# Inverse roots of the head norms as one power operation on GpSimd

## The chip, the cores and the metric

The kernel runs on one core of a Trainium2 chip. The core has TensorE (matrix products), VectorE and ScalarE (elementwise work), GpSimd (elementwise work and some DMA issues) and SyncE, which issues nearly all transfers. The metric is the device time of one execution in microseconds (us). In the profile TensorE is PE (its weight loads PEld), VectorE is DVE, ScalarE is ACT, GpSimd is POOL and SyncE is SP.

## The reference, cut to what matters

Two blocks of two layers each on a sequence of 256 rows of 1024 values, all in fp32. In the first block the first layer is causal differential attention (16 heads of 64), the second a dilated attention with three groups that share one set of keys and values. Each is followed by an MLP of width 4096. The second block has layers with a gated mixer, cross attention on a memory of 256 rows, and a gated MLP. What the change touches is the norm of each head of q and k ahead of the rotation, and the row norm of the memory:

```python
def rms_norm(x, gain):
    xf = x.astype(jnp.float32)
    y = xf * lax.rsqrt(jnp.mean(xf * xf, axis=-1, keepdims=True) + EPS)
    return (y * gain.astype(jnp.float32)).astype(x.dtype)

    q, k, v = jnp.split(h @ w_qkv, 3, axis=-1)
    q = apply_rope(rms_norm(q.reshape(B, S, 2 * H, D), q_gain), cos, sin)
    k = apply_rope(rms_norm(k.reshape(B, S, 2 * H, D), k_gain), cos, sin)
    ...
        mm = rmsnorm(mem, norm_mem[l])
        x = x + cross_attention(h, mm, xa_q[l], xa_k[l], xa_v[l], xa_o[l])
```

## The kernel before, in words

Every engine has its own queue of instructions, written out by hand, and semaphores join them: `mark(name, key)` names an event, `at(key)` is what another engine waits for, and `settle` lets an engine wait for its own instruction.

**Weights.** They come in 280 tiles of 1 MB (`tiles`), each 128 x 2048 values per partition row, into three buffers. ScalarE copies each tile to a rounded high half `whi` (L893), VectorE subtracts it from the raw tile to get the low half `wlo` (L1401, "the split"), and TensorE makes three products for each pair of blocks (high x high, high x low, low x high; L414 to L416). One tile of the ordinary form is 24 products. `tick()` in the queues of ScalarE and VectorE does the copy or the split of the tile that lies two ahead of the current one. A split waits in its queue behind all that stands before it.

**Units.** Attention is done in 8 units of 8 heads: units 0 and 1 (kind `a`) of the first layer, units 2 to 7 (kind `b`) of the second. A unit has three chunks of two tiles: q, k and v. ScalarE moves q and k out of PSUM to `qk_raw` and squares them (`sq`). On VectorE `heads_rms(i, s)` (s = 0 for q, 1 for k) sums the squares by head (L1467, 16 sums per partition) and calls `rsqrt`, the inverse root by an integer seed and three Newton steps: 12 operations on 16 elements, each waiting for the one before it (L1436 to L1444). GpSimd then rotates q or k with `rotate` in two halves (t = 0, 1) of five operations (L2024 to L2031); the last multiplies by the inverse roots `rqk`. TensorE turns the result (`unit_turn`, L384), computes scores (L480, L484), VectorE takes their maxima (L1482), ScalarE the exponentials (L973), and for kind `a` VectorE combines the two maps (`combine_a`, L1493 to L1502) before TensorE turns them (`turn_p`) and multiplies by the values.

**First attention.** The tiles of units 0 and 1, of the memory's keys and values and of the output run as slots n = 0 to 23. After tile n TensorE does `a_slot(n)`: for unit 0 the q turn in slot 6, the k turn in slot 7, scores in slots 8 to 11, `turn_p` in slots 10 to 13; for unit 1 the same from slot 11. VectorE does per slot, in this order: `combine_a`, the split of tile n + 2, maxima, and in slots 1, 3, 7 and 9 `heads_rms`. In slot 4 it computes the row norms of the memory with `rsqrt` (on 2 elements) and scales the memory by them (L1763); TensorE turns the memory in slots 11 and 12.

**Later units.** In `unit` the attention of the unit before is woven into the six tiles of the next one; the k turn of the unit before stands in the middle of the first tile. Unit 2 has no such work in its own tiles. After unit 5 GpSimd also weighs the group outputs (`group_outputs`, L2043 to L2050). The last unit is drained without tiles beside it (`drain_unit`), beginning with its k turn.

**Rope tables.** `tabs` holds, for each of 8 gains, cosine and sine times the gain. VectorE makes all 8 (L1723 to L1725) near the start, after the row norm of x; `a` units use tables 0 and 1, `b` units the other six.

Of the kernel before, what the change touches and what calls it, by code (L numbers as in the profile page):

```python
# [27 lines left out]
P = 128  # L28
EPS = 1e-6
# [69 lines left out]
def build(nc, a, a_c, out, known):  # L99

    S, D = a["x"].shape[1:]
    T = S // P
# [6 lines left out]
    with ctx:  # L109
# [3 lines left out]
        def sb(name, shape, dt=F32):  # L113
            return ctx.enter_context(nc.sbuf_tensor(name, shape, dt))
# [16 lines left out]
        rst = sb("rst", [P, 8])  # L131
        rqk = sb("rqk", [P, 2, T, 8])
        mx = sb("mx", [P, 8])
        WORK = 14208
        work = sb("work", [P, WORK])
        off = [0]
# [1254 lines left out]
        def _(dve):  # L1391
# [72 lines left out]
            def heads_rms(i, s):  # L1464
                for t in range(T):
                    dve.wait_ge(*at("sq", i, s, t))
                settle(dve, vec.tensor_reduce(st[:, 24:40].rearrange("p (t h) -> p t h", t=T),  # L1467
                                              sq.rearrange("p t (h d) -> p t h d", d=64), X, ALU.add),
                       "squares_read", "sq read", i, s)
                if i:  # L1470
                    dve.wait_ge(*at("rope", i - 1, s, T - 1))
                rsqrt(rqk[:, s].rearrange("p t h -> p (t h)"), st[:, 24:40], 16, 1.0 / 64, "rqk", i, s)

            def maxes(i, p):
                kind, g, half = units[i]
# [190 lines left out]
            def mlp(v, l):  # L1666
                G = FF // 512
                for j in range(G + 1):
                    if j == 0:
                        x_half(v, 1)  # L1670
                    if j < G:
                        tick()
                        tick()
                        for b in range(2):

                            if j:
                                dve.wait_ge(*at("up lo", v, j - 1, b))
                            dve.wait_ge(*at("acc free", c.ch, b))
                            vec.tensor_tensor(up_q[:, b, :], up_s[:, b, :], up_s[:, b, :], ALU.mult).then_inc(
                                *mark("relu_squared", ("up", v, j, b)))  # L1680
                        c.ch += 1
                        for b in range(2):
                            dve.wait_ge(*at("up hi", v, j, b))
                            k = 4 * (j % 2) + 2 * b
                            hi, lo = [h[:, k:k + 2, :].rearrange("p k s -> p (k s)") for h in hT[1]]
                            vec.tensor_tensor(lo, up_q[:, b, :], hi, ALU.subtract).then_inc(*mark("up_lo", ("up lo", v, j, b)))
                    if j == 1:
                        row_rms(v)
                        o = 2 * (v % 2)
                        dve.wait_ge(*at("rs", v))  # L1690
                        settle(dve, vec.tensor_tensor(st[:, 2:2 + T], rst[:, o:o + T], rst[:, o:o + T], ALU.mult),
                               "rsqrt_steps", "rs squared", v)
                    if j:
                        tick()
                    if 0 < j < G:
                        tick()
                down_to_x(v + 1, st[:, 2:2 + T])


            for u, n in ((0, N1), (1, N2)):  # L1700
                dve.wait_ge(*at("T", u))
# [16 lines left out]
            settle(dve, vec.tensor_reduce(lamt[:, 0:1], lamv[:, 0], X, ALU.add), "lambda_steps", "lam", 2)  # L1718
            vec.tensor_reduce(lamt[:, 1:2], lamv[:, 2], X, ALU.add).then_inc(*mark("lambda_steps", ("lam dots",)))
            row_rms(0)  # L1720
            for ti in range(2 + 2 * G3):
                g = gbc[:, ti]
                vec.tensor_tensor(tabs[:, 0, ti], cs[:, 0], bc(g, 1, T), ALU.mult)  # L1723
                vec.tensor_tensor(tabs[:, 1, ti, :, 0:32], cs[:, 1, :, 0:32], bc(g[:, 32:64], 1, T), ALU.mult)
                ins = vec.tensor_tensor(tabs[:, 1, ti, :, 32:64], cs[:, 1, :, 32:64], bc(g[:, 0:32], 1, T), ALU.mult)  # L1725
            ins.then_inc(*mark("tables_ready", ("tables",)))

            dve.wait_ge(*at("lam exps"))
            settle(dve, vec.tensor_tensor(lamt[:, 4:5], lamt[:, 3:4], lamt[:, 2:3], ALU.subtract), "lambda_steps", "lam", 3)
# [2 lines left out]
            for n in range(A_OUT):  # L1732
# [18 lines left out]
                for i in range(NA):  # L1751
                    if n == A_FROM[i] + 9:
                        norm_o(i)
                    if n == (A_FROM[0] + 11, A_MEM + 1)[i]:
                        c.tu = turned_at["o", i]
                        turn(4, hT[1], lambda k: gcol("sub", 0), 4 * i)
                if n == 4:
                    for t in range(T):
                        dve.wait_ge(*at("sumsq m", 0, t))
                    rsqrt(rst[:, 4:6], st[:, 4:6], T, 1.0 / D, "rs mem", 0)  # L1760
                    dve.wait_ge(*at("rs mem", 0))
                    for t in range(T):
                        ins = vec.tensor_scalar(memr[:, t, :], memr[:, t, :], rst[:, 4 + t:5 + t], None, ALU.mult)  # L1763
                    ins.then_inc(*mark("mem_scaled", ("mem scaled",)))
# [253 lines left out]
        def _(pool):  # L2018
# [31 lines left out]
                    g_.tensor_tensor(nat[:, t, cols], og[:, 0, t, cols], og[:, 2, t, cols], ALU.add).then_inc(  # L2050
                        *mark("grouped", ("o", 2, t)))

            pool.wait_ge(*at("tables"))
            for i in range(NU):
                kind, g, _h = units[i]
                for s in range(2):
                    ti = s if kind == "a" else 2 + G3 * s + g
                    for t in range(T):
                        if i or s or t:
                            pi, ps_, pt = (i, s, t - 1) if t else ((i, 0, T - 1) if s else (i - 1, 1, T - 1))  # L2060
                            pool.wait_ge(*at("rope", pi, ps_, pt))
                        pool.wait_ge(*at("sq", i, s, t))
                        pool.wait_ge(*at("rqk", i, s))
                        rotate(heads(qk_raw[s][:, t, :]), heads(rope_a), heads(rope_b), bc(tabs[:, 0, ti, t], 1, 8),
# [98 lines left out]
```

## Time and profile before

| | |
|---|---|
| median of 3 runs | 1848.86 us (1848.74 to 1849.14) |
| profiled execution, its time | 1850.4 us |
| its span, first to last instruction | 1848.1 us |
| matmuls (PE) busy | 1774.5 us, 96% |
| VectorE busy | 1115.4 us, 60% |
| ScalarE busy | 922.3 us, 50% |
| GpSimd busy | 281.1 us, 15% |
| mean granted TensorE clock | 0.991 |

The profile gives one execution. A wait of an engine is the idle time before an instruction, put down to the instruction on another engine that released it. Only the waits of an engine that has no other work to catch up with count for the end.

### The profile page before, as it was taken

What the parts mean: (1) busy time and instruction counts of PE and PEld (TensorE: products, weight loads), DVE (VectorE), ACT (ScalarE), POOL (GpSimd) and SP (SyncE); (2) the same over time, 40 slices, a digit from 0 to 9 for tenths busy, and PEclk for the clock granted to TensorE, in tenths of its full rate; (3) what the DMA queues carried; (4) which work ended last, traced back from release to release, by engine and by line L of the source; (5) the groups of instructions that cost most, each with busy time, mean ns of one, the idle gap of its engine ahead of it and who ended that gap; (6) DMA issues with size and microseconds to landing.
All of it is one profiled execution on the core that took longest, in us unless ns stands there. A gap on an engine that the chain in (4) does not pass through costs nothing.

```text
span 1848.1 us, 23334 instructions
## 1 busy us (share of the span) xinstructions
PE 1774.5 (96%) x9362; PEld 1496.7 (81%) x9362; DVE 1115.4 (60%) x1475; ACT 922.3 (50%) x1198; POOL 281.1 (15%) x212
## 2 busy tenths in 40 slices
PE   7879999997999999999999999999999999999997
PEld 6678899986888778999888887888888887878886
DVE  6767655575666566555547774655556747556554
ACT  6445544454556554444545455544455554554442
POOL 2620000026558661000120000000011000000000
PEclk9989999998999999999999999999999999999999
DMA  8325555553434423555554643555664454535551
GB/s 281 132 96 183 182 182 183 182 182 115 133 120 136 135 94 114 188 193 189 193 193 160 228 167 106 182 183 189 196 209 167 157 185 170 171 120 189 192 192 69
DMA packets 159322, 306.83 MB, mean 166 GB/s; under 512 B 5531, under 2 KB 53024, under 8 KB 158704
## 3 DMA queue, kind: packets, MB, share of 16 engines
q1 hardware_dynamic: 157792, 298.21, 48.3%
q0 software_dynamic: 1424, 7.14, 1.1%
q8 instruction: 74, 1.21, 0.3%
q14 instruction: 32, 0.26, 0.0%
HBM read 302.19 MB, written 3.15 MB: 165 GB/s over the span
## 4 chain that ended last, share of the span: by engine, by line
PE 81%; DVE 10%; ACT 4%; issue 2%; POOL 2%; DMA 0%; DVEq 0%; SPq 0%; ACTq 0%; POOLq 0%
PE ps L414 21%; PE ps L416 21%; PE ps L415 21%; PE ps L384 4%; PE ps L635 4%; PE ps L637 4%; PE ps L636 4%; DVE wlo L1401 4%; ACT whi L893 2%; ACT work L973 1%; DVE mx L1482 1%; PE ps L857 1%; PE ps L480 1%; DVE st L1467 1%; PE ps L831 1%
## 5 line engine op out<-in xcount | busy, mean ns | idle before, releaser
L1401 DVE TENSOR_TENSOR wlo<-raw,whi 128x2048 fp32r<-128x2048 f32 x280 | 653.6, 2339 | 486.4 <-ACT whi L893 486.0
L414 PE MATMUL ps<-whi,hT_hi 128*128 128x512 f32 x1968 | 780.4, 397 | 16.0 <-DVE wlo L1401 10.9
L416 PE MATMUL ps<-whi,hT_lo 128*128 128x512 f32 x1968 | 766.2, 389 | 0.0
L415 PE MATMUL ps<-wlo,hT_hi 128*128 128x512 f32 x1968 | 765.4, 389 | 0.0
L893 ACT ACTIVATE whi<-raw 128x2048 fp32r<-128x2048 f32 x280 | 535.8, 1914 | 376.8 <-PE ps L416 323.2
L414 PEld LDWEIGHTS ps<-whi,hT_hi 128*128 128x128 f32 x1968 | 371.7, 189 | 96.4 <-DVE wlo L1401 14.1
L416 PEld LDWEIGHTS ps<-whi,hT_lo 128*128 128x128 f32 x1968 | 370.9, 188 | 77.7
L415 PEld LDWEIGHTS ps<-wlo,hT_hi 128*128 128x128 f32 x1968 | 371.8, 189 | 71.2
L635 PE MATMUL ps<-hT_hi,whi 128*128 128x256 f32 x576 | 164.0, 285 | 0.1
L636 PE MATMUL ps<-hT_lo,whi 128*128 128x256 f32 x576 | 163.1, 283 | 0.0
L637 PE MATMUL ps<-hT_hi,wlo 128*128 128x256 f32 x576 | 163.1, 283 | 0.0
L2024 POOL TENSOR_TENSOR work<-work 128x512 f32<-128x512 f32 x32 | 72.6, 2269 | 364.8 <-DVE rqk L1444 363.5
L384 PE MATMUL ps<-ident,work 128*128 128x128 f32 (+1 forms) x530 | 77.8, 280 | 36.1 <-POOL work L2031 11.1
L635 PEld LDWEIGHTS ps<-hT_hi,whi 128*128 128x128 f32 x576 | 110.8, 192 | 1.1 <-issue 0.5
L636 PEld LDWEIGHTS ps<-hT_lo,whi 128*128 128x128 f32 x576 | 110.8, 192 | 0.5
L637 PEld LDWEIGHTS ps<-hT_hi,wlo 128*128 128x128 f32 x576 | 110.6, 192 | 0.0
L384 PEld LDWEIGHTS ps<-ident,work 128*128 128x128 f32 (+1 forms) x530 | 63.4, 144 | 52.0 <-POOL work L2031 11.7
L958 ACT ACTIVATE work<-ps,rst 128x512 f32<-128x512 f32 (+1 forms) x88 | 59.9, 682 | 91.1 <-PE ps L416 85.7
L973 ACT ACTIVATE work<-ps,work 128x256 f32<-128x256 f32 (+1 forms) x128 | 52.2, 422 | 79.8 <-DVE work L1484 79.8
L928 ACT ACTIVATE work<-ps 128x512 f32<-128x512 f32 (+1 forms) x92 | 50.0, 563 | 68.5 <-PE ps L384 68.5
L1417 DVE SCALAR_TENSOR_TENSOR hT_lo<-ps,gT,hT_hi 128x256 fp32r<-128x256 f32 x120 | 49.8, 477 | 55.8 <-ACT hT_hi L908 55.8
L908 ACT ACTIVATE hT_hi<-ps,gT 128x256 fp32r<-128x256 f32 x120 | 47.4, 478 | 41.2 <-PE ps L384 41.2
(175 smaller groups left out, 1226.6 us busy)
## 6 DMA issues: line engine op xcount, KB each, us to landing
raw<-in_w_in SPq DMA_DIRECT2D x46, 1024.0 KB, 5.1
raw<-in_w SPq DMA_DIRECT2D x88, 512.0 KB, 4.7
raw<-in_m_w_up SPq DMA_DIRECT2D x32, 1024.0 KB, 5.3
raw<-in_m_w_down SPq DMA_DIRECT2D x32, 1024.0 KB, 4.8
raw<-in_kv_w SPq DMA_DIRECT2D x24, 1024.0 KB, 5.1
raw<-in_w SPq DMA_DIRECT2D x22, 1024.0 KB, 4.9
raw<-in_a_w_qkv SPq DMA_DIRECT2D x12, 1024.0 KB, 6.6
raw<-in_b_w_q SPq DMA_DIRECT2D x12, 1024.0 KB, 5.1
```

Of the source, the lines that this page charges most:

```text
L384: ins = pe.transpose(ps[0:s.shape[1], TB + u % 2, j * P:j * P + n], s, ident[0:n, 0:n])
L414: pe.matmul(acc, xh, wh, start=start and k == 0, stop=False)
L415: pe.matmul(acc, xh, wl, start=False, stop=False)
L416: ins = pe.matmul(acc, xl, wh, start=False, stop=stop and k == kc - 1)
L635: pe.matmul(acc, wh, xh, start=k0 == k == nb % 2 == 0, stop=False)
L636: pe.matmul(acc, wh, xl, start=False, stop=False)
L637: ins = pe.matmul(acc, wl, xh, start=False, stop=k0 == 4 and k == 3 and nb % 2 == 1)
L893: sc.activation(whi[:, m % SPLIT, :], raw[:, m % RAW, :], CP).then_inc(*mark("hi_ready", ("hi", m)))
L958: ins = sc.activation(dst(t), ps[:, ACC + t, 0:n], fn, scale=scale)
L973: ins = sc.activation(prob(i, p, h)[:, a0:b0], ps[:, score_banks(i, p) + h, a0:b0], ACT.Exp, scale=SCALE, bias=mst[:, t, g, hh + h:hh + h ...
L1401: vec.tensor_tensor(wlo[:, m % SPLIT, :], raw[:, m % RAW, :], whi[:, m % SPLIT, :], ALU.subtract).then_inc(*mark("lo_ready", ("lo", m)))
L2024: g_.tensor_tensor(d_a, src, cos, ALU.mult)
```

## The change

The inverse root of a head norm leaves VectorE. VectorE only sums the squares; GpSimd computes mean plus epsilon (one multiply-add on 16 elements) and raises it to the power -0.5 (a second operation, whose exponent is a constant column `power`) ahead of the rotation. The sums now wait until GpSimd has read the ones before them. The memory norms of the first memory move on VectorE from slot 4 to slot 7, behind `heads_rms(1, 0)`. Two rope tables are made at the start, the six others in the first MLP, at its step j = 3.

```diff
+        power = sb("power", [P, 1])
...
             def heads_rms(i, s):
                 for t in range(T):
                     dve.wait_ge(*at("sq", i, s, t))
+                if i or s:
+                    dve.wait_ge(*(at("mean sq", i, 0) if s else at("mean sq", i - 1, 1)))
                 settle(dve, vec.tensor_reduce(st[:, 24:40].rearrange("p (t h) -> p t h", t=T),
                                               sq.rearrange("p t (h d) -> p t h d", d=64), X, ALU.add),
                        "squares_read", "sq read", i, s)
-                if i:
-                    dve.wait_ge(*at("rope", i - 1, s, T - 1))
-                rsqrt(rqk[:, s].rearrange("p t h -> p (t h)"), st[:, 24:40], 16, 1.0 / 64, "rqk", i, s)
...
+                    if l == 0 and j == 3:
+                        rope_tables(2, 2 + 2 * G3)
...
+            def rope_tables(first, last):
+
+                for ti in range(first, last):
+                    g = gbc[:, ti]
+                    vec.tensor_tensor(tabs[:, 0, ti], cs[:, 0], bc(g, 1, T), ALU.mult)
+                    vec.tensor_tensor(tabs[:, 1, ti, :, 0:32], cs[:, 1, :, 0:32], bc(g[:, 32:64], 1, T), ALU.mult)
+                    ins = vec.tensor_tensor(tabs[:, 1, ti, :, 32:64], cs[:, 1, :, 32:64], bc(g[:, 0:32], 1, T), ALU.mult)
+                ins.then_inc(*mark("tables_ready", ("tables", first)))
...
             row_rms(0)
-            for ti in range(2 + 2 * G3):
...
-            ins.then_inc(*mark("tables_ready", ("tables",)))
+            rope_tables(0, 2)
...
-                if n == 4:
+                if n == 7:
                     for t in range(T):
                         dve.wait_ge(*at("sumsq m", 0, t))
                     rsqrt(rst[:, 4:6], st[:, 4:6], T, 1.0 / D, "rs mem", 0)
...
-            pool.wait_ge(*at("tables"))
+            settle(pool, g_.memset(power[:], -0.5), "power_set", "power")
+            pool.wait_ge(*at("tables", 0))
             for i in range(NU):
+                if i == NA:
+                    pool.wait_ge(*at("tables", 2))
                 kind, g, _h = units[i]
                 for s in range(2):
                     ti = s if kind == "a" else 2 + G3 * s + g
+                    if i or s:
+                        pool.wait_ge(*(at("rope", i, 0, T - 1) if s else at("rope", i - 1, 1, T - 1)))
+                    pool.wait_ge(*at("sq read", i, s))
+                    rr = rqk[:, s].rearrange("p t h -> p (t h)")
+                    settle(pool, g_.tensor_scalar(rr, st[:, 24:40], 1.0 / 64, EPS, ALU.mult, ALU.add), "mean_squares", "mean sq", i, s)
+                    g_.tensor_tensor(rr, rr, power[:].to_broadcast([P, 16]), ALU.pow).then_inc(*mark("head_scales", ("rqk", i, s)))
                     for t in range(T):
```

## Rows read from the trace of the kernel before

**Rows 1.** The page, busy time of each engine over the span.
```profile
PE 1774.5 (96%) x9362; PEld 1496.7 (81%) x9362; DVE 1115.4 (60%) x1475; ACT 922.3 (50%) x1198; POOL 281.1 (15%) x212
```
**Rows 2.** Waits of TensorE over the span: us in total, times, longest.
```profile
PE ps L384 <- POOL work L2031: 11.1, 2, 9.8
PE ps L414 <- DVE wlo L1401: 10.9, 4, 6.7
PE ps L384 <- DVE work L1502: 7.0, 2, 6.1
...
PE ps L384 <- ACT work L973: 1.7, 2, 1.3
```
**Rows 3.** Windows: start:end, us, busy PE, PEld, DVE, ACT, POOL, then PEclk, DMA.
```profile
22.00:51.00 29.00, 29.00 (x129) 24.01 (x128) 26.06 (x63) 17.81 (x19) 14.10 (x11) 1.00 0.63 217
...
59.70:66.40 6.70, 0.02 (x2) 0.01 (x1) 6.59 (x7) 2.49 (x3) 3.73 (x4) 0.72 0.00 0
66.40:70.00 3.60, 3.60 (x10) 2.89 (x11) 3.60 (x2) 0.00 (x0) 0.00 (x0) 0.57 0.68 202
...
192.00:394.00 202.00, 201.88 (x1267) 182.93 (x1267) 115.60 (x110) 96.29 (x92) 0.00 (x0) 1.00 0.55 183
...
427.30:437.20 9.90, 0.08 (x1) 0.00 (x0) 1.67 (x1) 0.00 (x0) 9.47 (x8) 0.70 0.64 217
```
**Rows 4.** Timeline of VectorE and TensorE, slots 1 to 7: start us, length us.
```profile
31.77 1.22 DVE L1467 TENSOR_REDUCE st<-work 128x16 f32<-128x1024 f32 x1 [0.26 <-ACT work L1172]
...
42.65 1.22 DVE L1467 TENSOR_REDUCE st<-work 128x16 f32<-128x1024 f32 x1 [1.65 <-ACT work L1172]
...
50.64 0.18 DVE L1444 SCALAR_TENSOR_TENSOR rqk<-nw 128x16 f32<-128x16 f32 x1
...
53.07 0.50 PE L414 MATMUL ps<-whi,hT_hi 128*128 128x512 f32 x1 [1.41 <-DVE wlo L1401]
...
61.04 3.10 DVE L1763 TENSOR_SCALAR wide<-wide,rst 128x1024 f32<-128x1024 f32 x2
```
**Rows 5.** Timeline of VectorE, slot 9: the head norm of (unit 1, k).
```profile
89.63 1.21 DVE L1467 TENSOR_REDUCE st<-work 128x16 f32<-128x1024 f32 x1
...
94.96 0.17 DVE L1444 SCALAR_TENSOR_TENSOR rqk<-nw 128x16 f32<-128x16 f32 x1
```
**Rows 6.** Timeline of VectorE, GpSimd and TensorE, end of the last unit.
```profile
663.32 1.21 DVE L1467 TENSOR_REDUCE st<-work 128x16 f32<-128x1024 f32 x1
...
667.21 3.30 POOL L2024 TENSOR_TENSOR work<-work 128x512 f32<-128x512 f32 x1 [2.70 <-DVE rqk L1444]
...
681.71 1.09 PE L384 MATMUL ps<-ident,work 128*128 128x128 f32 x8 [1.26 <-POOL work L2031]
```
**Rows 7.** Timeline of GpSimd, rotations of unit 0.
```profile
35.68 3.17 POOL L2024 TENSOR_TENSOR work<-work 128x512 f32<-128x512 f32 x1 [35.23 <-DVE rqk L1444]
...
44.89 1.31 POOL L2024 TENSOR_TENSOR work<-work 128x512 f32<-128x512 f32 x1
46.16 0.74 POOL L2025 TENSOR_TENSOR work<-work 128x256 f32<-128x256 f32 x1
...
62.21 1.38 POOL L2031 TENSOR_TENSOR work<-work,rqk 128x512 f32<-128x512 f32 x1
```
**Rows 8.** Timeline of ScalarE, the high halves of tiles 6 and 7.
```profile
42.45 1.91 ACT L893 ACTIVATE whi<-raw 128x2048 fp32r<-128x2048 f32 x1
46.32 1.92 ACT L893 ACTIVATE whi<-raw 128x2048 fp32r<-128x2048 f32 x1 [1.97 <-PE ps L416]
```
**Rows 9.** Group of VectorE instructions, a rope table: busy us, mean ns of one.
```profile
L1723 DVE TENSOR_TENSOR work<-cs,work 128x128 f32<-128x128 f32 x8 | 2.3, 286 | 0.0
```
**Rows 10.** Timeline of VectorE and GpSimd, unit 2.
```profile
402.10 1.21 DVE L1467 TENSOR_REDUCE st<-work 128x16 f32<-128x1024 f32 x1
...
420.90 3.18 POOL L2024 TENSOR_TENSOR work<-work 128x512 f32<-128x512 f32 x1 [0.41 <-DVE rqk L1444]
```
**Rows 11.** The page, DMA queues: packets, MB, share.
```profile
q8 instruction: 74, 1.21, 0.3%
```

More of the change, by code:

```diff
@@ L1720, in _ @@
             row_rms(0)
-            for ti in range(2 + 2 * G3):
[L1722 to L1725, printed above, removed]
-            ins.then_inc(*mark("tables_ready", ("tables",)))
+            rope_tables(0, 2)
             dve.wait_ge(*at("lam exps"))
@@ L2057, in _ @@
                     ti = s if kind == "a" else 2 + G3 * s + g
+                    if i or s:
[4 more added lines that the diff above has]
+                    g_.tensor_tensor(rr, rr, power[:].to_broadcast([P, 16]), ALU.pow).then_inc(*mark("head_scales", ("rqk", i, s)))
                     for t in range(T):
-                        if i or s or t:
-                            pi, ps_, pt = (i, s, t - 1) if t else ((i, 0, T - 1) if s else (i - 1, 1, T - 1))
-                            pool.wait_ge(*at("rope", pi, ps_, pt))
+                        if t:
+                            pool.wait_ge(*at("rope", i, s, t - 1))
                         pool.wait_ge(*at("sq", i, s, t))
```

## The prediction

> **What bounds the kernel now.** First the page's busy times: the matmuls fill 96% of the span, VectorE 60%, ScalarE 50%, GpSimd 15% [rows 1]. So the time is TensorE's own work plus the places where it stands still, and an operation taken from VectorE is worth only what it does to those places. The waits of TensorE come next [rows 2]: 11.1 us on the last multiply of the rotation on GpSimd (L2031), 10.9 us on the low halves of weight tiles (L1401), 7.0 us on `combine_a` (L1502), 1.7 us on the exponentials of two head pairs (L973). The windows [rows 3] show what follows a long wait: TensorE had been idle for the 6.7 us up to 66.4, and the 3.6 us after that ran at a granted clock of 0.57, mostly the 1.2 GHz level, which costs about 1.6 us more.
>
> Three places carry the waits. **Place A**, 51 to 117 us (slots 6 to 11 of the first attention). VectorE is the queue that is late: the head norm of (unit 0, k) is reduced from 42.65 to 43.9 and its inverse root ends at 50.8, 12 tiny operations that take 6.9 us because GpSimd is rotating at the same time; then one weight split, for which TensorE waits 1.41 us until 53.07, then the memory norm of slot 4 (its root from 53.0 to 61.0, the scaling 3.1 us), and only then the split that tile 7 needs [rows 4]. Later the root of (unit 1, k), 90.85 to 95.1, stands ahead of `combine_a` [rows 5], on which TensorE waits 6.1 of those 7.0 us, and VectorE is then busy without a break to the turn of the memory. **Place B**, 427.3 to 437.2: the k rotation of the first `b` unit; nothing precedes it in TensorE's queue, 9.9 us idle [rows 3]. **Place C**, the last unit: 1.26 us on the same rotation, which began when the root of the last head norm ended [rows 6].
>
> **What an instruction on GpSimd costs, and how the two engines hinder each other.** A rotation multiply of 128x512 takes 1.31 us undisturbed, of 128x256 0.74 us [rows 7]. The line through both is 0.17 us + 2.2 ns per element, so 16 elements cost 0.21 us. The same multiply takes 3.17 us when a weight split is running on VectorE [rows 7]: each split (2.3 us) that meets GpSimd at work costs it about 2.0 us, and GpSimd's operations likewise stretch VectorE's tiny ones. The Trainium skill (SBUF — State Buffer, Who interferes with whom) says that a VectorE instruction with two SBUF inputs blocks a GpSimd one that reads SBUF, and that a reduction never does; the trace agrees (3.17 against 1.31 us). By that rule the two new operations on GpSimd can be blocked too, and the reduce that stays on VectorE cannot.
>
> **The change, part by part.** Per head norm (16 of them) VectorE loses 12 operations, 2.5 us undisturbed (reduce over at 664.5, rotation at 667.2 [rows 6]) and 4.2 to 6.9 us beside GpSimd. GpSimd gains two: a multiply-add on 16 elements, 0.2 us, and a power on 16 elements. With two hand-overs of 0.1 us I call all that P. No row shows a power. From below it can't be less than the multiply, 0.2 us: P = 0.6. From above I take the 12 Newton operations done on GpSimd, 12 x (0.21 + 0.08) = 3.5 us: P = 3.9. It is one instruction that reads its data once, so I take 1.3 us, between the two and about one 512-element multiply: **P = 1.7**. The GPSIMD Engine Reference of the Trainium skill (Engine selection) advises VectorE for elementwise work, at about twice the speed; no row here prices a power on either.
>
> *Place A.* The chain on GpSimd now starts at the first reduce (over at 33.0 us [rows 4], where the rotation began at 35.68 [rows 7]) and is without a gap: four half rotations of 5.3 us (21.2), 2P, and the splits that meet it. TensorE no longer waits at 51.5 and 59.7: the split of tile 6 no longer stands behind the root (weight copy ready at 44.4, split done about 47.7 behind one rotation step), that of tile 7, copied by 48.2, is ready at 50.7 [rows 8]. A tile is 24 products of 0.225 us, 5.4 us, by the window in which TensorE never waits [rows 3]; a turn of 8 transposes is 0.9. So tile 6 runs from 51.6, the q turn follows at 57.0, tile 7 runs 57.9 to 63.3 and then needs (unit 0, k) rotated. Before, that was done at 63.6 [rows 7] with three splits in the way; now six lie in the way, since VectorE and TensorE are not held: 33.0 + 21.2 + 3.4 + 6 x 2.0 = 69.6. So the 6.7 us stall on the split becomes a 6.3 us stall on the rotation: turn at 69.6, tile 8 over at 69.6 + 0.9 + 5.4 + 1.6 (low clock) = 77.5, where it was 66.4 + 1.6 + 5.4 + 0.9 + 5.4 = 79.7. The memory norm in slot 7 starts after the reduce of (unit 1, q), about 66.4, beside GpSimd, so 8 + 3 us, to 78; the split of tile 10 to 80.5; the first maxima of the scores, which stood at 81.3, at 80.5. Gain so far 0.8 us. Then the root of (unit 1, k) is gone between its reduce and `combine_a`: 4.2 us. VectorE's unbroken chain up to 113 us keeps its length, so the low clock that goes after 100.7 gives nothing more: TensorE waits for VectorE there. Its slots 12 on move with it. **Place A: 4.8 us gained.** It is 5 to 7 for P = 0.6. For P = 3.9 tile 8 ends 2.1 us later than before and the gain is about 2.
>
> *Slot 4 to 7.* The memory norm needs to be done by the turn in slot 11 (110 us); 78 us is ahead of that. Behind it queue the split of tile 10 and the maxima, priced above. No DMA moves.
>
> *Rope tables.* Six of eight sets leave the start: 6 x 3 operations, at most 18 x 0.29 = 5.2 us [rows 9] and, as the sets followed each other every 0.47 us, 2.8 us. The split behind them was done before tile 2 wanted it, so nothing is gained there. In the first MLP, VectorE is busy 115.6 of 202 us and TensorE 201.9 [rows 3]; splits are two tiles (11 us) ahead, so the 2.8 us cost nothing. Without that cover they would cost 2.8.
>
> *Place B.* GpSimd is the chain from the reduce of (unit 2, q), over at 403.3, to the end of the second rotation: 403.3 + 21.2 + 2P + 5 splits x 2.0 = 434.5 + 2P. Before it was 406.0 + 21.2 + 10 = 437.2, as measured; the root on VectorE for k was hidden under the q rotation (rotation of k from 420.9, right behind that of q; reduce of q from 402.1 [rows 10]). So break-even is P = 1.35; at 1.7 it ends at 437.9: **0.7 us lost**, 1.5 us gained at P = 0.6, 5.1 lost at 3.9. The order of splits can move this by one.
>
> *Unit 6.* The root of (unit 6, q) runs beside the group outputs, so it is long, and holds a split and the next maxima; the exponentials behind them are what TensorE waits for, 1.7 us in two waits [rows 2]. They go: **1.6 us gained**. In units 3 to 5 the k rotation ended 2.8 us ahead of its turn (485.2 against 488.0 in unit 3), and P instead of 2.6 us only adds to that.
>
> *Place C.* Reduce over at 664.5, GpSimd free at the same time; the rotation starts 2.6 - P earlier: **0.9 us gained**, 1.26 at P = 0.6 and 1.3 lost at 3.9.
>
> **Sum:** 4.8 - 0.7 + 1.6 + 0.9 = 6.6 us. The profiled execution took 1850.4 us with a span of 1848.1; 6.6 less is 1843.8. The median of the runs shown is 1848.86, 1.5 us under it, so the forecast is **1842.3 us**. At P = 0.6: 6 + 1.5 + 1.6 + 1.3 = 10.4, 1838.5. At 3.9: 2 - 5.1 + 1.6 - 1.3 = -2.8, 1851.7. One us of P costs about 4 us.
>
> **Rivals.**
> 1. *The power is dear and the new wait takes the place of the old.* P of 2.5 to 4: the rotations come late at B and C as much as VectorE is relieved at A, 1846 to 1852. For it: GpSimd does each operation in a loop of its own, 2.2 ns per element for a plain multiply. Against: 16 elements are few.
> 2. *The other side: the power takes over 5 us.* One mechanism, the k rotation of the first `b` unit and that of every later one come after their turn. The slack of units 3 to 5, 2.8 us, grows to 5.4 - P and is gone at P = 5.4. At P = 6: B loses 9.3, A about 2, C 3.4, unit 6 gains 1.6, the steady units 3 to 6 lose 0.6 each: some 15 us, 1864. It decides from P = 3.2, where the sum is nil, and from 4.1 the kernel is measurably slower.
> 3. *The first power fetches its code.* The instruction queue moves 1.21 MB in 74 packets during the run [rows 11], so code is fetched while the kernel runs. A load at 33 us stands in the chain of place A alone; with 6 us of it the first stall ends at 75.6, A gains nothing or loses 1, and the rest stays: 1847 to 1848. The GPSIMD Engine Reference (Instruction dispatch) gives about 6 us for the first call of a freshly loaded function; no row shows whether power is one, so the case goes by the bound of one stall as long as the one there now (6.7 us).
> 4. *The stall at slot 7 doesn't come.* If splits and rotations pass each other more cheaply than 2.0 us each, TensorE runs on at 63.3 and place A gives the whole 6.7 + 1.6 + part of 6.1: 1836. Against it: the pattern of 3.17 beside 1.31 us.
>
> **Chances and range.** Forecast (P up to 2.4) 0.54; rival 1, 0.16; rival 2, 0.15; rival 3, 0.07; rival 4, 0.08. The range, with rival 4 in and the dearer half of rival 2 out, is 1836 to 1856; the forecast's own range is 1838 to 1846. A measurement of this kernel tells 0.2%, 3.7 us, from no change. Faster by more than that: 0.54 + 0.08, less the forecast's slow edge, 0.60; within it 0.24; slower 0.16.
>
> **What would show it.** The power's own row: under 2 us if I am right. No wait on L1401 near 60 us; in its place one of 4 to 8 us on L2031 near 63 to 70. The wait on L1502 near 95 reduced to 2 to 3 us. At 427 a wait on L2031 of 9 to 11 us. No wait on ScalarE's L973 near 605, none or 0.4 us at the last unit. VectorE busy some 40 to 60 us less, which by itself gives nothing. The forecast fails if the power is far from 1.3 us, or if the splits fall otherwise on GpSimd's chain than counted.

## The result, and the profile after

The kernel takes 1846.82 us after the change (median of 20 runs, 1844.72 to 1850.23), against 1850.24 us before (20 runs on the same chips, 1848.67 to 1852.45). The ratio is 0.9984 with an interval of 0.9978 to 0.9990: 0.16% faster, 3.0 us by the ratio and 3.4 by the medians, within what I had called no change (0.2%) and about half of the forecast 6.6 us of gain. The sign was right and the time lies in the range; the size of the gain is wrong.

The page of the kernel after: busy us by engine. VectorE is busy 57 us less and GpSimd 45 us more than in [rows 1].

```profile
PE 1779.7 (96%) x9362; PEld 1500.6 (81%) x9362; DVE 1058.4 (57%) x1283; ACT 923.2 (50%) x1198; POOL 326.5 (18%) x245
```

The groups of GpSimd after, one row per operation: busy us, mean ns of one, then idle time before them. The first is the price that no row of before could give.

```profile
L2072 POOL TENSOR_TENSOR rqk<-rqk,power 128x16 f32<-128x16 f32 x16 | 46.5, 2909 | 1.3
...
L2071 POOL TENSOR_SCALAR rqk<-st 128x16 f32<-128x16 f32 x16 | 7.3, 456 | 319.5 <-DVE st L1470 319.1
```

The waits of TensorE after (total, times, longest). All lines have moved down: L384, L414, L1401 and L2031 of [rows 2] are L385, L415, L1402 and L2037 here.

```profile
PE ps L385 <- POOL work L2037: 21.7, 5, 8.9
...
PE ps L415 <- DVE wlo L1402: 2.0, 1, 2.0
...
PE ps L385 <- DVE work L1502: 0.9, 1, 0.9
```

Waits on the splits fell from 10.9 us to 2.0, those on `combine_a` from 7.0 to 0.9, and waits on GpSimd's rotation rose from 11.1 us in two to 21.7 in five. The timeline of TensorE after has the five, and (104.06) the wait of the turn right behind the memory's, until VectorE has made the memory's low halves:

```profile
68.05 1.97 PE L385 MATMUL ps<-ident,work 128*128 128x128 f32 x8 [5.54 <-POOL work L2037]
...
104.06 0.52 PE L385 MATMUL ps<-ident,work 128*128 128x128 f32 x3 [3.91 <-DVE hT_lo L1418]
...
414.49 1.27 PE L385 MATMUL ps<-ident,work 128*128 128x128 f32 x8 [2.40 <-POOL work L2037]
...
430.21 1.97 PE L385 MATMUL ps<-ident,work 128*128 128x128 f32 x8 [8.91 <-POOL work L2037]
...
631.04 1.97 PE L385 MATMUL ps<-ident,work 128*128 128x128 f32 x8 [3.56 <-POOL work L2037]
...
679.93 1.09 PE L385 MATMUL ps<-ident,work 128*128 128x128 f32 x8 [1.25 <-POOL work L2037]
```

The same points in the timeline of TensorE before, where [rows 6] doesn't have them (the q turn of unit 2, 421.20 before, has no wait); at 635.81 it does not wait:

```profile
73.38 1.03 PE L384 MATMUL ps<-ident,work 128*128 128x128 f32 x8
...
113.26 0.52 PE L384 MATMUL ps<-ident,work 128*128 128x128 f32 x3 [2.98 <-DVE hT_lo L1417]
...
437.22 1.97 PE L384 MATMUL ps<-ident,work 128*128 128x128 f32 x8 [9.84 <-POOL work L2031]
...
635.81 1.03 PE L384 MATMUL ps<-ident,work 128*128 128x128 f32 x8
```

These points are the same work in every kernel, so one can follow a gain along them. The first weight product starts at 15.3 to 16.8 us in the different profiles (it waits for transfers), so the table counts from there: 16.18 before, 16.42 after.

| us from the first weight product to | k turn, unit 0 | turn behind the memory's (end of A) | k turn, unit 2 (B) | k turn, unit 6 | k turn, last unit (C) |
|---|---|---|---|---|---|
| before | 57.20 | 97.08 | 421.04 | 619.63 | 665.53 |
| after | 51.63 | 87.64 | 413.79 | 614.62 | 663.51 |
| multiply for power | 50.51 | 89.30 | 412.00 | 609.97 | 654.57 |
| Newton everywhere | 52.97 | 97.58 | 421.68 | 619.58 | 665.47 |
| power, memory norm in slot 4 | 54.12 | 90.17 | 416.49 | 617.25 | 666.07 |
| power in units 0, 1 (first) | 52.43 | 87.34 | 411.93 | 611.85 | 657.76 |
| power in units 0, 1 (again) | 51.88 | 86.77 | 411.23 | 610.87 | 656.74 |
| power in all but unit 6 | 52.84 | 88.83 | 415.55 | 613.89 | 659.81 |

How far to trust it: up to the end of A the rows "after", "power in units 0, 1" (both) and "power in all but unit 6" run the same instructions, and they stand there at 86.77 to 88.83. A difference below some 2 us between two rows proves nothing by itself.

Read the first two rows: 9.4 us are gained by the end of place A, 2.2 of them go at B (7.25 left), 5.0 are left at the k turn of unit 6, 2.0 at that of the last unit. Another 1.0 goes right behind it (fourth row of the windows below: 8.2 us at a clock of 0.79, where before takes 7.2 from 681.71 to 688.92), and the profiled spans differ by 0.6 us (1848.1 and 1847.5). The profiled execution of the kernel after took 1849.29 us, 2.5 over its median, so it shows a worse case than usual, with 1 us gained where the medians have 3.4.

The windows after: start:end, us, then busy time of PE, PEld, DVE, ACT, POOL, then PEclk, DMA share and GB/s. Behind the waits of 5.5, 8.9 and 3.6 us TensorE runs at 0.50 to 0.59, as in the third row of [rows 3]: the 1.2 GHz level, or mostly so.

```profile
68.05:72.00 3.95, 3.95 (x14) 3.47 (x15) 2.87 (x11) 2.54 (x3) 3.69 (x3) 0.50 0.00 0
...
430.20:437.00 6.80, 6.79 (x23) 5.73 (x24) 0.15 (x1) 3.11 (x3) 0.00 (x0) 0.59 0.00 0
631.00:636.00 5.00, 4.96 (x16) 4.28 (x17) 0.00 (x0) 1.53 (x3) 0.00 (x0) 0.50 0.45 175
...
679.93:688.09 8.16, 6.51 (x39) 3.70 (x40) 2.38 (x6) 4.99 (x19) 0.00 (x0) 0.79 0.08 32
```

**What happens at place A.** The timelines of VectorE and GpSimd after (start, length), three stretches:

```profile
30.82 1.22 DVE L1470 TENSOR_REDUCE st<-work 128x16 f32<-128x1024 f32 x1 [1.91 <-ACT work L1173]
32.66 2.29 DVE L1402 TENSOR_TENSOR wlo<-raw,whi 128x2048 fp32r<-128x2048 f32 x1 [0.62 <-ACT whi L894]
...
32.53 2.93 POOL L2072 TENSOR_TENSOR rqk<-rqk,power 128x16 f32<-128x16 f32 x1
35.61 1.29 POOL L2030 TENSOR_TENSOR work<-work 128x512 f32<-128x512 f32 x1
...
88.86 0.55 DVE L1498 TENSOR_SCALAR work<-work 128x128 f32<-128x128 f32 x2
89.44 0.75 DVE L1502 SCALAR_TENSOR_TENSOR work<-work 128x128 f32<-128x128 f32 x2
...
88.79 2.90 POOL L2072 TENSOR_TENSOR rqk<-rqk,power 128x16 f32<-128x16 f32 x1
...
69.82 1.42 DVE L1769 TENSOR_SCALAR wide<-wide,rst 128x1024 f32<-128x1024 f32 x2
```

The split of 32.66 lies inside the power of 32.53 and neither is stretched: 2.29 us is a split alone, and 2.93 is the power's mean. Before, the same split met the rotation and cost it 2 us [rows 7]. It is not an accident of one pair: twelve of the sixteen powers have a split that starts 0.13 to 2.43 us into them, every one of these splits takes 2.29 us, and no power takes more than 2.93. The same at 88.86: `combine_a` runs beside a power and takes 1.3 us in its two large operations. Before, it ran beside a rotation and took 4.0:

```profile
96.62 1.44 DVE L1498 TENSOR_SCALAR work<-work 128x128 f32<-128x128 f32 x2
98.10 2.56 DVE L1502 SCALAR_TENSOR_TENSOR work<-work 128x128 f32<-128x128 f32 x2
```

The memory norm in slot 7 gains in the same way. Its last Newton steps and the scaling (69.82) lie beside the power of 68.37 to 71.29; the root takes 3.8 us (66.03 to 69.79) and the scaling 1.4, in all 5.2 us where the prediction counted 8 + 3.

**What happens at B and in unit 6.** The timeline of GpSimd after:

```profile
394.25 2.19 POOL L2071 TENSOR_SCALAR rqk<-st 128x16 f32<-128x16 f32 x1 [224.06 <-DVE st L1470]
396.53 2.92 POOL L2072 TENSOR_TENSOR rqk<-rqk,power 128x16 f32<-128x16 f32 x1
...
593.53 2.26 POOL L2071 TENSOR_SCALAR rqk<-st 128x16 f32<-128x16 f32 x1
595.87 2.91 POOL L2072 TENSOR_TENSOR rqk<-rqk,power 128x16 f32<-128x16 f32 x1
...
613.58 2.91 POOL L2072 TENSOR_TENSOR rqk<-rqk,power 128x16 f32<-128x16 f32 x1
...
629.94 1.04 POOL L2037 TENSOR_TENSOR work<-work,rqk 128x512 f32<-128x512 f32 x1
```

From the group outputs of unit 5 (which end at 593.44) to the end of the k rotation of unit 6 (631.0), GpSimd has no gap. Both powers and a multiply-add that a split holds for 2.26 us stand in that chain, and at its end TensorE waits 3.56 us where it did not wait before. The slack is no smaller there than in unit 3: in the kernel before the k rotation of unit 6 ends at 633.00, 2.8 us ahead of its turn at 635.81.

```profile
631.95 1.05 POOL L2031 TENSOR_TENSOR work<-work,rqk 128x512 f32<-128x512 f32 x1
```

Two things use it up. The chain from the end of the group outputs to the end of that rotation is 37.5 us after (593.44 to 630.98) and 33.6 before (599.43 to 633.00), 4.0 longer. And without its waits on the exponentials TensorE comes to the turn 8.3 us sooner than before, the group outputs only 6.0. 2.8 - 4.0 - 2.3 = -3.5, the wait of 3.56.

At B the chain from the reduce to the turn grew from 33.9 us (403.3 to 437.2) to 36.0 (394.25 to 430.21).

### The profile page after: what moved, and what is told of

It reads as the page before. It is cut to its first block, busy times and chain, and to the rows that moved or that the text cites. A ratio compares the mean times of both kernels' runs of the same rounds, so it can differ in the third digit from the quotient of the medians.

```text
span 1847.5 us, 23177 instructions
## 1 busy us (share of the span) xinstructions
PE 1779.7 (96%) x9362; PEld 1500.6 (81%) x9362; DVE 1058.4 (57%) x1283; ACT 923.2 (50%) x1198; POOL 326.5 (18%) x245
## 4 chain that ended last, share of the span: by engine, by line
PE 80%; POOL 7%; DVE 6%; ACT 4%; issue 2%; DMA 0%; SPq 0%; DVEq 0%; POOLq 0%; ACTq 0%
PE ps L415 21%; PE ps L417 20%; PE ps L416 20%; PE ps L385 4%; PE ps L636 4%; PE ps L638 4%; PE ps L637 4%; DVE wlo L1402 3%; ACT whi L894 2%; POOL work L2036 1%; POOL work L2030 1%; ACT work L974 1%; POOL rqk L2072 1%; POOL work L2037 1%; POOL work L2031 1%
## 5 line engine op out<-in xcount | busy, mean ns | idle before, releaser
L1402 DVE TENSOR_TENSOR wlo<-raw,whi 128x2048 fp32r<-128x2048 f32 x280 | 653.1, 2336 | 540.2 <-ACT whi L894 540.0
L415 PE MATMUL ps<-whi,hT_hi 128*128 128x512 f32 x1968 | 781.9, 397 | 7.2 <-DVE wlo L1402 2.0
L415 PEld LDWEIGHTS ps<-whi,hT_hi 128*128 128x128 f32 x1968 | 372.4, 189 | 87.1 <-issue 9.2
L385 PE MATMUL ps<-ident,work 128*128 128x128 f32 (+1 forms) x530 | 79.5, 284 | 39.3 <-POOL work L2037 21.7
L385 PEld LDWEIGHTS ps<-ident,work 128*128 128x128 f32 (+1 forms) x530 | 64.6, 146 | 55.2 <-POOL work L2037 23.5
L906 ACT ACTIVATE hT_hi<-ps 128x512 fp32r<-128x512 f32 x44 | 25.5, 598 | 77.0 <-PE ps L385 77.0
```

The lines of the kernel that those rows point to most:

```text
L385: ins = pe.transpose(ps[0:s.shape[1], TB + u % 2, j * P:j * P + n], s, ident[0:n, 0:n])
L415: pe.matmul(acc, xh, wh, start=start and k == 0, stop=False)
L1402: vec.tensor_tensor(wlo[:, m % SPLIT, :], raw[:, m % RAW, :], whi[:, m % SPLIT, :], ALU.subtract).then_inc(*mark("lo_ready", ("lo", m)))
```

## The experiments

All kernels are the one after with one edit, of which the diffs show the heart. Lines of theirs move again by 4 to 8 (L389 is the turn, L2045 the last multiply) where the edit adds lines. Differences between two kernels are those of their medians; where the ratios to the kernel before, each taken beside its own runs of that kernel, say something else, that stands in brackets.

**1. A multiply in the power's place.** It leaves out the inverse roots of the head norms: the heads are scaled by minus half their mean square.

```diff
-g_.tensor_tensor(rr, rr, power[:].to_broadcast([P, 16]), ALU.pow)
+g_.tensor_tensor(rr, rr, power[:].to_broadcast([P, 16]), ALU.mult)
```

> The power operation on GpSimd is replaced by a multiply of the same 16 elements, so the inverse root is left out and the scores are those of unnormed heads; all else is as in the changed kernel. Theory (the power's 2.9 us is what stands in GpSimd's chain at the first b unit, at unit 6 and at the last unit): the two small operations cost 0.6 instead of 3.3 us, the waits on the rotation shrink to 4 to 5 us at the first b unit and go at unit 6 and in the last unit, and place A keeps its 9 us: 12 to 15 us below the kernel before, near 1836. Rival (the power is hidden and the rest of the change sets the time): no change from the changed kernel, 0.1 to 0.2% below the kernel before.

Measured: 1839.46 us, ratio to before 0.9938 (0.9926 to 0.9951), 7.4 us under the kernel after (8.5 by the ratios). Its GpSimd group, and rows of its timeline:

```profile
L2072 POOL TENSOR_TENSOR rqk<-rqk,power 128x16 f32<-128x16 f32 x16 | 3.5, 217 | 1.3
...
97.32 2.17 DVE L1502 SCALAR_TENSOR_TENSOR work<-work 128x128 f32<-128x128 f32 x2
...
65.81 0.66 PE L385 MATMUL ps<-ident,work 128*128 128x128 f32 x4 [4.04 <-POOL work L2037]
...
104.60 0.66 PE L385 MATMUL ps<-ident,work 128*128 128x128 f32 x2 [6.31 <-DVE hT_lo L1418]
```

The arithmetic of the power costs 7 to 8 us in all, so its price is the mis-sized term. This run also tests the rest of the working: with a multiply P is about 0.8 us (31.29 to 32.14, then 50.54 to 51.28), and the gain is 10.8 us (11.5 by the ratio) where the prediction had 10.4 for its lower bound, P = 0.6. I had expected 12 to 15 us, with all of A's gain kept; it was not. In the table the multiply is 1.7 us *behind* the power at the end of A (within the scatter named above), although each multiply is 2.7 us shorter than a power. In its timeline six splits stretch an operation of GpSimd before the first k turn, in the kernel after four: the other two ran inside powers, which gives back 4 of the 5.4 us. Then both `combine_a` meet a rotation (2.13 and 2.17 us in L1502, against 0.75 and 2.52), and TensorE waits 6.31 us at the turn behind the memory's in place of 3.91. So the multiply gains nothing at A; its gain over the kernel after lies behind it: 3.4 us at B, 2.9 more by unit 6, 4.3 more by C.

**2. Newton everywhere** (the inverse root on VectorE as before; memory norm in slot 7 and late tables kept).

```diff
+def by_power(i, s): return False      # else: rsqrt on VectorE, as before
```

> All inverse roots stay on VectorE as Newton steps; only the memory norm in slot 7 and the later rope tables are changed. Theory (at place A the gain needs both the memory norm out of the way and the root of the head norms off VectorE): the wait near 60 us falls from 6.7 to 2 to 4 us, the one near 95 on combine_a stays at 5 to 6 us, units 2 to 7 as before: 2 to 5 us below the kernel before. Rival (the move of the memory norm is the whole gain at A): 9 us below, near 1841.

Measured: 1850.77 us, ratio 1.0002 (0.9993 to 1.0011). Two of its rows of TensorE:

```profile
69.35 1.97 PE L389 MATMUL ps<-ident,work 128*128 128x128 f32 x8 [4.32 <-POOL work L2045]
...
113.96 0.88 PE L389 MATMUL ps<-ident,work 128*128 128x128 f32 x3 [4.51 <-DVE hT_lo L1422]
```

Slot 7 alone gains 4.2 us by the first k turn (52.97 against 57.20) and has lost them all at the turn behind the memory's (97.58 against 97.08): the memory norm and the roots now stand one behind the other on VectorE in slots 7 to 11, and TensorE waits 3.69 us on the exponentials at 87.75 and 4.51 us at 113.96. The 2 to 5 us of gain that I expected from slot 7 did not come, nor did the rival's 9; the wait on `combine_a` (1.27 us at 101.27) has only changed places with those.

**3. Power everywhere, memory norm back in slot 4.**

```diff
-                if n == 7:
+                if n == 4:
```

> The changed kernel with the memory norm back in slot 4. Theory: VectorE, free of the head root, does the memory norm between the splits of tiles 6 and 7 and is done by about 58 us, when tile 7 is wanted, so the time is within 2 us of the changed kernel. Rival (the old wait of 6.7 us on the split comes back): 4 to 6 us above the changed kernel, at or above the kernel before.

Measured: 1849.99 us, ratio 0.9997 (0.9988 to 1.0006), 3.2 us above the kernel after (2.4 by the ratios, whose intervals just overlap). The first k turn comes 2.5 us later than in it (54.12 against 51.63): the norm ends at 53.1, and the two splits queued behind it run one after the other into a rotation (2.57 and 2.79 us for operations of 1.29 and 0.74).

```profile
53.02 5.59 DVE L1402 TENSOR_TENSOR wlo<-raw,whi 128x2048 fp32r<-128x2048 f32 x2
...
53.89 2.57 POOL L2030 TENSOR_TENSOR work<-work 128x512 f32<-128x512 f32 x1
56.42 2.79 POOL L2031 TENSOR_TENSOR work<-work 128x256 f32<-128x256 f32 x1
```

At the turn behind the memory's it still stands 2.5 us behind the kernel after and 6.9 ahead of the one before. So power alone gains most of A and pays it back in B, unit 6 and C; slot 7 adds 2.5 us, but only with the power. That is 3.2 us of time where my theory allowed 2 and the rival wanted 4 to 6; and no wait on the split came back, as the rival had it, but the wait on the rotation grew, from 5.54 to 6.88 us.

**4 and 5. Power in units 0 and 1 only; power in all units but unit 6.** Newton on VectorE elsewhere.

```diff
+def by_power(i, s): return i < NA                  # experiment 4
+def by_power(i, s): return i != NA + G3 + 1        # experiment 5
```

> The power on GpSimd only for units 0 and 1; units 2 to 7 take their roots by Newton steps on VectorE as in the kernel before; memory norm and tables as changed. Theory: place A keeps its 9.2 us and the first b unit, unit 6 and the last unit are as before: 8 to 10 us below the kernel before, near 1841. Rival (the gain of place A is given back later whatever the later units do, as with a clock or a transfer): as the changed kernel, 3 us below.

> The changed kernel, but unit 6 alone takes its roots by Newton steps on VectorE. Theory (in unit 6 GpSimd has no gap after the group outputs, so both powers stand in the chain to the k turn): the 3.6 us wait on the rotation near 631 goes, with the low clock behind it, and the 1.3 us wait on the exponentials near 607 comes back: 3 to 5 us below the changed kernel, near 1843. Rival (the wait near 631 comes from the power of unit 5 or from the order of the splits): within 1 us of the changed kernel.

Measured: 1843.00 us, ratio 0.9958 (0.9944 to 0.9972), and 1843.59 us, ratio 0.9969 (0.9957 to 0.9980). Both are faster than the kernel before, and lie 3.8 and 3.2 us below the kernel after (4.8 and 2.8 by the ratios; the second one's interval just overlaps that of the kernel after). The gain of A is not given back whatever follows. The first was run again with experiment 9; TensorE's timeline in that run:

```profile
597.20 0.87 PE L389 MATMUL ps<-ident,work 128*128 128x128 f32 x6 [1.25 <-ACT work L978]
...
626.47 1.04 PE L389 MATMUL ps<-ident,work 128*128 128x128 f32 x8
```

The wait at the k turn of unit 6 is gone in both, and the waits of 1.3 and 0.4 us on the exponentials are back, as in the kernel before [rows 2]. From the k turn of unit 6 to that of the last unit these kernels take 45.9 us, as before; the kernel after takes 48.9. So unit 6 alone is worth some 3 us of time, and B, units 3 to 5 and C together little more: the two kernels are not told apart.

**6. The power in two halves of 8 elements.**

```diff
+g_.tensor_tensor(rr[:, 0:8], rr[:, 0:8], power[:].to_broadcast([P, 8]), ALU.pow)
+g_.tensor_tensor(rr[:, 8:16], rr[:, 8:16], power[:].to_broadcast([P, 8]), ALU.pow)
```

> The power on 16 elements is cut into two powers on 8. If the 2.9 us is paid per element, two halves take 1.45 us each and the time is that of the changed kernel; if it is mostly fixed, each half takes 2 to 2.9 us, the head norms cost 1 to 3 us more and the time is 4 to 12 us above the changed kernel. I expect mostly per element: halves of 1.5 us.

Measured: 1853.70 us, ratio 1.0024 (1.0013 to 1.0035), slower than before and 6.9 us above the kernel after (7.4 by the ratios). Its two halves, by tile: shortest, median and longest in ns.

```profile
L2072 POOL TENSOR_TENSOR rqk<-rqk,power x16: 1644/1645/3729, 32.6 to 667.1; 128x8 f32<-128x8 f32 x16
L2073 POOL TENSOR_TENSOR rqk<-rqk,power x16: 1631/1634/3499, 34.2 to 668.7; 128x8 f32<-128x8 f32 x16
```

Undisturbed, 8 elements take 1.64 us and 16 take 2.91: 0.16 us per element and some 0.4 us that every operation pays. So the price is mostly per element, as I expected, but the time did not stay that of the changed kernel. Two halves take 0.4 us more than one power, and a half that starts inside a split is held: 2.26 us at 34.21, 3.73 at 53.44, 3.50 at 401.31, each beside a split that had begun before it. On average (1.80 us for a half) each norm is 0.7 us dearer, and the kernel loses 6.9 us by it: some 10 us for a us of P here, against 3 between P = 0.8 and P = 3.5 (experiment 1) and the 4 that I had worked out. The wait at the first k turn grew to 8.76 us, those at B to 4.00 and 9.47.

**7. All rope tables at the start, as before.**

```diff
-                    if l == 0 and j == 3:
-                        rope_tables(2, 2 + 2 * G3)
+            rope_tables(2, 2 + 2 * G3)      # behind rope_tables(0, 2)
```

> The changed kernel with all rope tables made at the start again. Theory: the 2.8 us lie beside TensorE's first tiles; the first split behind them ends about 29.3 us where tile 2 wants it at 29.7, so within 1 us of the changed kernel. Rival (VectorE's early lead is part of the gain at A): 2 to 3 us above it.

Measured: 1847.86 us, ratio 0.9993 (0.9984 to 1.0002). One us above the kernel after (1.7 by the ratios), which these runs can't tell from nothing. Its waits on the rotation are those of the kernel after but for the second at B, 10.52 us in place of 8.91, and one row is worth a look:

```profile
632.41 1.09 PE L385 MATMUL ps<-ident,work 128*128 128x128 f32 x8 [3.58 <-POOL work L2036]
```

The wait is as long as in the kernel after (3.56), but the turn behind it takes 1.09 us, not 1.97: here the clock fell later. From here to the last unit's k turn (680.01) it is 47.6 us, 1.7 more than without the wait, where the kernel after loses 3.0.

**8. As experiment 4, with Newton for (unit 0, q) too.** It takes away the power that hides the first split.

```diff
+def by_power(i, s): return i < NA and (i or s)
```

> Power on GpSimd for units 0 and 1 except (unit 0, q), whose root is by Newton steps; units 2 to 7 by Newton steps. Theory: there VectorE is free and takes 2.5 us against 3.3 on GpSimd, so the k rotation of unit 0 ends about 1 us earlier, the wait near 68 us falls to 4.5, and part of it is kept: 0 to 1 us below the kernel with power in units 0 and 1. Rival (the order in which splits and rotations meet decides): 1 to 2 us above it.

Measured: 1845.65 us, ratio 0.9979 (0.9970 to 0.9988), 2.6 us above experiment 4 (3.9 by the ratios): my theory (0 to 1 us below) was wrong, and the loss is larger than the rival's. Timelines of VectorE, GpSimd and TensorE:

```profile
53.84 2.29 DVE L1406 TENSOR_TENSOR wlo<-raw,whi 128x2048 fp32r<-128x2048 f32 x1 [3.35 <-ACT whi L898]
...
35.22 3.18 POOL L2038 TENSOR_TENSOR work<-work 128x512 f32<-128x512 f32 x1 [34.40 <-DVE rqk L1449]
...
53.97 4.96 POOL L2081 TENSOR_TENSOR rqk<-rqk,power 128x16 f32<-128x16 f32 x1
...
71.47 0.90 PE L389 MATMUL ps<-ident,work 128*128 128x128 f32 x3 [8.49 <-POOL work L2045]
```

The first split now stretches the rotation (3.18 us) as before. And the next power starts 0.13 us *after* a split and takes 4.96 us, where in the kernel after the power starts 0.13 us *before* one and takes 2.93. A power of 2.9 us cheapens A when it starts first, and the first k turn comes 3.5 us later without it (55.94 against 52.43).

**9. Power in units 0, 1 and for (unit 6, q)**, beside a repeat of experiment 4: does the power take the 1.3 and 0.4 us of waits on the exponentials away, if the k root stays on VectorE?

```diff
+def by_power(i, s): return i < NA or (i, s) == (NA + G3 + 1, 0)
```

> Power in units 0 and 1 and for (unit 6, q) alone, all others by Newton steps. Theory: the root of (unit 6, q) goes from between a split and the next maxima on VectorE, so the waits near 599 and 608 (1.28 and 0.39 us) go, and with only one power in unit 6 the k rotation is 0 to 1.5 us late at most: 0.5 to 1.7 us below the kernel with power in units 0 and 1. Rival (one power is already too much for GpSimd after the group outputs): a wait of 2 us or more on the rotation near 625, and 1 us or more above it.

> The kernel with power in units 0 and 1 once more, on the same chip as the one beside it: 6 to 9 us below the kernel before.

Measured: 1845.47 us (1839.92 to 1847.28), ratio 0.9971 (0.9959 to 0.9984), and for the repeat 1840.78 us (1840.64 to 1842.88), ratio 0.9953 (0.9940 to 0.9967). The second lies 4.7 us below the first on the same chip (3.3 by the ratios). Neither account that I had fits: the waits of 1.25 and 0.39 us are gone and the k turn of unit 6 does not wait on the rotation, so one power is not too much for GpSimd there; but waits of 0.84 us on ScalarE (614.54) and 1.47 us on VectorE (620.00) took their place. The window behind them, first of experiment 9, then of the repeat:

```profile
620.00:630.00 10.00, 10.00 (x43) 8.69 (x43) 2.29 (x1) 3.68 (x5) 2.95 (x3) 0.66 0.36 111
```

```profile
620.00:630.00 10.00, 9.48 (x54) 8.26 (x55) 2.67 (x2) 5.59 (x7) 2.79 (x3) 1.00 0.44 125
```

At 0.66 the window holds 43 records of TensorE in place of 54, and the kernel that was 0.6 us ahead at the q turn of unit 6 is 2.8 us behind at its k turn. Five of its six runs are slower than all five of the repeat, one (1839.92) is faster. So this doesn't pay as a rule. Power in units 0 and 1 alone is the best version found that computes the roots: 0.42 and 0.47% faster than before in its two runs.

## Why the size was wrong, step by step

Gains and losses in us by place: as forecast with P = 1.7, by the same formulas with the measured P of 3.5 (A is interpolated between its values for 1.7 and 3.9), and as the profiled execution of the kernel after has them, which is one of its slower ones (1.0 us gained for 3.4 by the medians).

| | A | B, to unit 5 | unit 6 | C | sum |
|---|---|---|---|---|---|
| forecast, P = 1.7 | 4.8 | -0.7 | 1.6 | 0.9 | 6.6 |
| the same formulas, P = 3.5 | 2.5 | -4.3 | 1.6 | -0.9 | -1.1 |
| measured | 9.4 | -3.2 | 2.1 - 6.3 | -1.0 | 1.0 |

- **The price P is the step that failed.** I took 1.3 us for the power and 1.7 us for P; the power takes 2.91 us and P is 3.5 (from the end of the reduce at 32.04 to the rotation at 35.61) where no split holds it. My reason, "one instruction that reads its data once", priced the reading; it is the computing that costs, 0.16 us per element against the 2.2 ns of a multiply. The upper bound, 12 Newton operations or 3.9 us, was the nearer row. This is rival 1, whose 1846 to 1852 us hold the result; its chance of 0.16 was too low. Rival 2 (over 5 us) and rival 3 fell: the first power takes 2.93 us, the mean 2.91, so no power fetched code for a visible time.
- **That the sign came out right is in part luck.** With the true P my own sum is a loss of about 1 us. At the low end the same sum holds (10.4 us forecast, 10.8 measured with a multiply), so it fails just where the power is long: what a long power shelters was not in it, nor what it does to unit 6.
- **Place A: forecast 4.8, measured 9.4, in spite of the dearer power.** The method held for the first wait: at the measured 2P of 7.0 and *four* stretched operations it gives 32.04 + 21.2 + 7.0 + 8.0 = 68.2, measured 68.05. The six stretched operations were right for a short power (experiment 1 has six; with its 2P of 1.6 the sum is 31.3 + 21.2 + 1.6 + 12.0 = 66.1, measured 65.81). What I missed is that splits run free beside a power; so do the memory norm (5.2 us for the 11 that I counted) and `combine_a` (1.3 us for 4.0, so that no wait on L1502 is left at this place, where I left 2 to 3; the 0.9 us above are a later one, at 147.56, that the kernel before has too). The wait of 4 to 8 us near 63 to 70 came (5.54), and none on the split. Rival 4 is thereby false as a whole, but half its mechanism was there.
- **Place B: forecast 0.7 lost, measured 2.2 up to the k turn and 1.0 more up to unit 5** (whose k turn is at 579.30 after and 585.27 before, 6.2 us ahead from the first weight product). By my formula P = 3.5 would lose 4.3; one of its five splits (397.88) fell mostly inside the power of 396.53 and cost the rotation 0.4 us in place of 2.0, which leaves a loss of 2.7 for the 2.2 measured. The 8.91 us at the k turn, just short of the forecast 9 to 11 and of the 10.52 in experiment 5, which has the same power there, are no gain: TensorE came to the wait late. From the q turn to the k turn it is 15.72 us in both kernels, and of these the work took 6.8 us after, at a low clock, and 5.2 in experiment 5. A low clock ahead of such a wait costs nothing. The windows, first of the kernel after, then of experiment 5:

```profile
414.49:421.30 6.81, 6.80 (x26) 5.33 (x26) 3.00 (x1) 2.99 (x3) 6.55 (x4) 0.75 0.21 80
```

```profile
415.29:420.49 5.20, 5.20 (x26) 4.13 (x26) 1.52 (x1) 2.89 (x3) 4.94 (x4) 1.00 0.26 100
```

- **Unit 6: forecast 1.6 gained, measured 2.1 gained and 6.3 lost.** The waits on the exponentials did go: TensorE is 6.2 us ahead at the k turn of unit 5 and 8.3 at the turn of its last probabilities (617.28, where before stands at 625.33). Then 3.3 us went at the k turn and 3.0 in the low clock behind it. I had let P "only add" to a slack of 2.8 us. The slack was there, but a P of 3.5 is longer than the 2.6 that it replaced, a split holds the multiply-add for 2 us more, and TensorE's own gain of 2.3 us comes off the slack as well.
- **Place C: forecast 0.9 gained.** The wait at the turn is unchanged (1.25 and 1.26 us), with another 1.0 us lost behind it at a lower clock in this profile. Break-even was P = 2.6 in my working and P is 0.8 over it; but a split starts inside the power (665.30) and so stretches the rotation by 0.8 us less (2.50 in place of 3.30).
- **Tables: nothing, as forecast** (experiment 7). VectorE's 57 us gave nothing by themselves: experiment 3 has them too and is no faster than before.
- Not settled: how much TensorE loses at the lower clock behind a given wait (below).

The Trainium skill (SBUF — State Buffer, Who interferes with whom) says of the ports that VectorE and GpSimd share that the order of issue decides who blocks, not the shape of the operation. The rows agree for rotations and splits, for the multiply-add held for 2.26 us and for a power that starts behind a split (4.96 us). They don't for a split that starts inside a power: it takes its usual 2.29 us. Here the measurement decides. That a power reads its data at its start and then only computes would fit, and is not shown.

## What to carry to other kernels

An operation moved off a half-idle engine is priced where it lands: ask in each place whether that engine's chain ends at a wait, and move it only where it doesn't, or where something else is sheltered by it; the same power, with the memory norm moved behind it, gained some 8 us in two units and gave 4 to 5 of them back in the other six. Price an unknown function by the nearest operation that does its arithmetic, not by the size of its operands. Before you credit slack, take off it what your change gains for the engine that will come asking: unit 6 had 2.8 us, and lost 2.3 of them to TensorE's own gain.

## What the runs showed of the hardware that I had not expected

- The power on GpSimd takes some 0.4 us and 0.16 us per element and partition row: 1.64 us for 8, 2.91 for 16, undisturbed. A split started 0.13 to 2.43 us after it is not held (2.29 us, twelve of twelve in the kernel after), and does not hold it; a power started 0.13 us after a split is held for 2.0 us (4.96).
- A wait of 3.6 us of TensorE cost 1.7 us more behind it in one kernel (experiment 7) and 3.0 in another (after), by how long the granted clock stayed low. Two waits of 0.84 and 1.47 us were followed by a granted clock of 0.66 over 10 us (experiment 9), while those of 1.25, 0.39 and 1.28 us in the repeat of experiment 4 (597.20, 606.52, 620.52) were not. What decides is open.
